# Expert weights of a MoE layer in longer contiguous runs: 16 KB and 8 KB per partition in place of 8 KB and 4 KB

**Profiler page.** The page is one execution under the profiler, slowest core; times in us unless marked ns, Lnnn a source line. Parts: engine busy times, 40 slices in busy tenths (PEclk is TensorE's granted clock), DMA queues, the critical chain, the costliest instruction groups (busy, mean ns, idle before and its releaser), DMA issues.

```text
span 1418.8 us, 18083 instructions
## 1 busy us (share of the span) xinstructions
PE 1354.0 (95%) x6392; PEld 694.5 (49%) x6392; DVE 435.9 (31%) x1164; ACT 273.9 (19%) x562; POOL 23.3 (2%) x52
## 2 busy tenths in 40 slices
PE   8999999999999999999999989999999999989998
PEld 6887777897677333333433333333333333333333
DVE  4036342545832213313222122322213222132222
ACT  4222724212313111110111101111011111101111
POOL 3000000000000000000000000000000000000000
PEclk9999999999999999999999999999999999999999
DMA  8854322113597799999999999999999999999996
GB/s 262 255 160 138 94 64 88 61 60 125 190 346 307 308 358 419 418 418 417 417 418 419 418 417 416 418 418 417 418 416 416 419 418 418 418 416 417 419 417 256
DMA packets 119369, 464.48 MB, mean 327 GB/s; under 512 B 7555, under 2 KB 43501, under 8 KB 86512
## 3 DMA queue, kind: packets, MB, share of 16 engines
q1 hardware_dynamic: 117632, 458.29, 81.5%
q0 software_dynamic: 1520, 5.40, 1.3%
q10 hardware_dynamic: 176, 0.22, 0.1%
HBM read 459.09 MB, written 5.83 MB: 328 GB/s over the span
## 4 chain that ended last, share of the span: by engine, by line
PE 57%; DMA 18%; SPq 16%; DVE 4%; ACT 2%; issue 2%; DVEq 0%; ACTq 0%
PE bank L663 53%; DMA ring<-in_w_mlp 18%; SPq L508 16%; PE bank L667 4%; DVE arena L2178 1%; DVE arena L2184 0%; DVE arena L2187 0%; DMA arena<-in_x_prompt 0%; ACT arena L1377 0%; DVE arena L2180 0%; ACT arena L1514 0%; DVE arena L2181 0%; ACT ring L1399 0%; ACT arena L1513 0%; ACT L1377 0%
## 5 line engine op out<-in xcount | busy, mean ns | idle before, releaser
L663 PE MATMUL bank<-ring,arena 128*64 128x512 f32 (+3 forms) x3272 | 720.0, 583 | 42.1 <-DMA ring<-in_w_mlp 31.5
L663 PEld LDWEIGHTS bank<-ring,arena 128*64 128x64 f32 (+2 forms) x3272 | 234.0, 138 | 481.1 <-issue 357.8
L663 PE MATMUL bank<-arena 128*128 128x264 f32 (+18 forms) x1264 | 302.6, 394 | 8.2 <-ACT arena L1377 1.7
L663 PE MATMUL bank<-arena,ring 128*128 128x264 f32 (+1 forms) x1136 | 265.7, 389 | 2.5 <-ACT ring L1399 1.2
L663 PEld LDWEIGHTS bank<-arena 128*128 128x128 f32 (+7 forms) x1264 | 172.5, 180 | 130.4 <-issue 90.4
L663 PEld LDWEIGHTS bank<-arena,ring 128*128 128x128 f32 x1136 | 211.6, 191 | 46.6 <-issue 11.3
L2166 DVE COPY arena<-bank 128x512 f32<-128x512 f32 x32 | 22.1, 692 | 548.2 <-PE bank L663 548.2
L667 PE MATMUL bank<-arena 128*128 128x128 f32 (+5 forms) x712 | 103.9, 281 | 8.1 <-DMA arena<-in_x_prompt 5.9
L667 PEld LDWEIGHTS bank<-arena 128*128 128x128 f32 (+5 forms) x712 | 79.7, 142 | 61.2 <-issue 54.3
L1654 ACT ACTIVATE arena<-bank 128x512 f32<-128x512 f32 x32 | 19.1, 597 | 411.1 <-PE bank L663 411.1
L1650 ACT ACTIVATE arena<-bank 64x512 f32<-64x512 f32 x63 | 37.3, 592 | 148.6 <-PE bank L663 147.8
(11 more groups left out here) (325 smaller groups left out, 422.8 us busy)
## 6 DMA issues: line engine op xcount, KB each, us to landing
ring<-in_w_mlp SPq DMA_DIRECT2D x381, 1024.0 KB, 21.6
ring<-in_w_in SPq DMA_DIRECT2D x25, 1024.0 KB, 5.2
ring<-in_w_branch SPq DMA_DIRECT2D x6, 1024.0 KB, 10.2
ring<-in_w_mem_kv SPq DMA_DIRECT2D x4, 1024.0 KB, 16.5
ring<-in_cache_mem_k SPq DMA_DIRECT2D x4, 1024.0 KB, 5.4
ring<-in_cache_mem_v SPq DMA_DIRECT2D x4, 1024.0 KB, 6.9
ring<-in_w_out SPq DMA_DIRECT2D x4, 1024.0 KB, 9.6
arena<-in_w_mlp SPq DMA_DIRECT2D x3, 1024.0 KB, 12.3
```

Of the source, the lines that this page charges most:

```text
L663: return nc.tensor.matmul(out, lhsT, rhs, start=start, stop=stop, skip_group_check=True)
```

**Timings so far.**

| what | value |
|---|---|
| median of 3 runs | 1419.38 us (1418.38 to 1419.42) |
| span of the profiled execution | 1418.8 us |
| TensorE (PE) busy | 1354.0 us, 95% of the span |
| VectorE, ScalarE busy | 435.9 us (31%), 273.9 us (19%) |
| weight queue (q1) | 458.29 MB, 81.5% of 16 engines' span |
| expert weight transfers | 384 of 1024 KB |
| chain that ended last | PE 57%, DMA 18%, SyncE's queue 16% |

**Computes.**

```python
def moe_ffn(x2, w_router, b_router, w_mlp1, b_mlp1, w_mlp2, b_mlp2):
    logits = x2.astype(F32) @ w_router.astype(F32) + b_router.astype(F32)
    top_val, top_idx = lax.top_k(logits, TOP_K)
    gate = jax.nn.softmax(top_val, axis=-1)
...
    def expert_block(args):
        tok, gb, e = args
        hmid = x2[tok] @ w_mlp1[e] + b_mlp1[e]          # w_mlp1[e]: 1024 x 2048
        glu = jnp.minimum(hmid[:, :D_FF], SWIGLU_LIMIT)
        lin = jnp.clip(hmid[:, D_FF:], -SWIGLU_LIMIT, SWIGLU_LIMIT)
        act = glu * jax.nn.sigmoid(SWIGLU_ALPHA * glu) * (lin + 1.0)
        y = act @ w_mlp2[e] + b_mlp2[e]                 # w_mlp2[e]: 1024 x 1024
        return y.astype(F32) * gb[:, None]
```

**Change tried.** The rows of the first matrix are dealt to partitions in pairs of neighbours: partition p holds rows 2p and 2p+1 of a group of 256, so that one transfer brings 2 MB with 16 KB in one run for each partition. The second matrix gets runs of 8 KB in the same way, in transfers of 1 MB. To match, the h2 rows are written with permuted columns when they are evicted from PSUM, and the turned hidden rows and the first bias are read with a stride of two. A pair of ring places is released and waited for together. A fourth spare place is made by moving constants and two temporaries in the arena.

```diff
-    N_SPARE = len(SPARE_FREE)
-    spare_landed = [sem(f"spare_landed{i}") for i in range(N_SPARE)]
+    N_SPARE = 4
+    spare_landed = [sem(f"spare_landed{i}") for i in range(len(SPARE_FREE))]
...
         if known == 1 and p < N_SPARE:
-            eng.wait_ge(spare_landed[p], 16)
+            if p != 1:
+                eng.wait_ge(spare_landed[max(0, p - 1)], 16)
+            return
+        if p % 2:
             return
...
-    spare = [cols(scr, 0, SLOT), cols(scr, SLOT, SLOT), cols(region_cv, 12 * T, SLOT)]
+    spare = [cols(scr, 0, 2 * SLOT), cols(region_cv, 12 * T, SLOT), arena[:, at_early:at_early + SLOT]]
...
-        w1 = A["w_mlp1"][0].rearrange("e (k p) n -> e k p n", p=P)
-        w2 = A["w_mlp2"][0].rearrange("e (j k p) n -> e j p k n", p=P, k=2)
+        w1 = A["w_mlp1"][0].rearrange("e (k p t) n -> e k p (t n)", p=P, t=2)
+        w2 = A["w_mlp2"][0].rearrange("e (j p t) n -> e j p (t n)", p=P, t=2)
 
         def load(e, p, dst, signal):
-            if p < 8:
-                src = w1[bass.ds(e, 1), p, :, :].rearrange("e p n -> p (e n)")
+
+            if p < 8 and p % 2 == 0 and dst.shape[1] == 2 * SLOT:
+                src = w1[bass.ds(e, 1), p // 2, :, :]
+            elif p < 8:
+                a = SLOT * (p % 2)
+                src = w1[bass.ds(e, 1), p // 2, :, a:a + SLOT]
             else:
-                src = w2[bass.ds(e, 1), p - 8, :, :, :].rearrange("e p k n -> p (e k) n")
-                dst = grid(dst, D)
-            sp.dma_start(dst, src).then_inc(signal, 16)
-
-        def load_expert(e, item, ps=range(SLOTS)):
+                q = p - 8
+                src = w2[bass.ds(e, 1), 2 * (q % 2) + q // 2, :, :]
+            sp.dma_start(dst, src.rearrange("e p n -> p (e n)")).then_inc(signal, 16)
+
+        def ring_place(s, p):
+
+            if p >= 8:
+                return ring[:, s, :]
+            return ring[:, s:s + 2, :].rearrange("p s n -> p (s n)")
+
+        def load_expert(e, item, ps=(0, 2, 4, 6, 8, 9, 10, 11)):
 
             for p in ps:
                 s = expert_slot(p)
                 if p < 8:
-                    sp.wait_ge(*at("mm1", item * 8 - 8 + (p + 1)))
+                    sp.wait_ge(*at("mm1", item * 8 - 8 + (p + 2)))
                 else:
                     sp.wait_ge(*at("mm2", item * 4 - 4 + (p - 7)))
-                load(e, p, ring[:, s, :], landed[s])
+                load(e, p, ring_place(s, p), landed[s])
...
-                w = expert_piece(k, known).rearrange("p (g j r n) -> p g r j n", g=2, r=2, n=P)
+                w = expert_piece(k, known)
                 for g in range(2):
                     for r in range(2):
-                        ins = mm(grid(H[g][64 * r:64 * r + 64, :], P), xg[:, k, BLK * u:BLK * u + BLK], w[:, g, r, :, :],
+                        a = D * g + 512 * r
+                        ins = mm(H[g][64 * r:64 * r + 64, :], xg[:, k, BLK * u:BLK * u + BLK], w[:, a:a + 512],
                                  start=(k == 0), stop=(k == KD - 1))
...
-                    for jj in range(2):
-                        j = 2 * half + jj
-                        ins = tr(TB[half][:, 256 * g + P * jj:256 * g + P * jj + P], h_sb[:, 512 * g + P * j:512 * g + P * j + P])
+                    for s in range(2):
+                        a = 512 * g + 256 * half + s
+                        ins = tr(TB[half][:, 256 * g + P * s:256 * g + P * s + P], h_sb[:, a:a + 255:2])
...
                     for r in range(2):
-                        ins = mm(YB[64 * r:64 * r + 64, :], act_e[:, BLK * (2 * j + k):BLK * (2 * j + k) + BLK],
+                        a = 256 * (j // 2) + P * k + BLK * (j % 2)
+                        ins = mm(YB[64 * r:64 * r + 64, :], act_e[:, a:a + BLK],
                                  ring[:, s, D * k + 512 * r:D * k + 512 * r + 512], start=(j == 0 and k == 0),
                                  stop=(j == 3 and k == 1))
...
-                fn(h2_nat[0:n, c, 512 * j:512 * j + 512], B[H2_BANKS[c][j]][0:n, :], ACT.Copy,
+                fn(h2_nat[0:n, c, 512 * j:512 * j + 512].rearrange("n (k t p) -> n k p t", t=2, p=P),
+                   B[H2_BANKS[c][j]][0:n, :].rearrange("n (k p t) -> n k p t", t=2, p=P), ACT.Copy,
```

More of the change, by code:

```diff
@@ L191, in grid @@
         return v.rearrange("p (k n) -> p k n", n=n)
[L194 to L197, removed]
+    ident, ones, tri_strict = take(P), take(P), take(P)
     slot_iota = take(P)
@@ L212, in build_program @@
     xT, hT = grid(xT_flat, T), grid(hT_flat, T)
+    at_early = top[0]
+    blk64, tri_incl, diag16 = take(P), take(P), take(P)
+    neg_dist = take(3 * P)
+    neg_dist_s = take(P)
     at_qsk = top[0]
@@ L305, in build_program @@
     N_PRE = len(pieces)
-    SPARE_FREE = [("gdn_stored", 1), ("gdn_stored", 1), ("ms_q", 1)]
+    SPARE_FREE = [("gdn_stored", 1), ("ms_q", 1), ("o_ready", 1)]
     landed_at, landed_pre = [], [0] * SLOTS
@@ L352, in expert_piece @@
         if known == 1 and p < N_SPARE:
-            return spare[p]
+            return spare[0][:, SLOT * p:SLOT * p + SLOT] if p < 2 else spare[p - 1]
         return ring[:, expert_slot(p, 2 if known is None else known), :]
@@ L427, in build_program @@
     mT = grid(cols(cv_flat, 0, KD * T), T)
-    mtmp = grid(cols(region_q, 320, 2 * T), T)
+    mtmp = grid(cols(region_mem, 0, 2 * T), T)
     sq3 = cols(region_q, 320, 4 * T)
@@ L474, in build_program @@
     put = moe(T)
-    y_e = cols(region_q, 0, 1024)
+    y_e = cols(hT_flat, 1024, 1024)
     y_out = h2_nat
@@ L514, in load_expert @@
                 if p < 8:
-                    sp.wait_ge(*at("mm1", item * 8 - 8 + (p + 1)))
+                    sp.wait_ge(*at("mm1", item * 8 - 8 + (p + 2)))
                 else:
                     sp.wait_ge(*at("mm2", item * 4 - 4 + (p - 7)))
-                load(e, p, ring[:, s, :], landed[s])
+                load(e, p, ring_place(s, p), landed[s])
         sp.wait_ge(*at("o_ready", 1))
[L522 to L525, removed]
+        for i, p in enumerate((0, 2, 3)):
+            sp.wait_ge(*at(*SPARE_FREE[i]))
+            load(1, p, spare[i], spare_landed[i])
+        for p in (0, 2, 8, 9, 10, 11, 4, 6):
             s = expert_slot(p, 0)
-            sp.wait_ge(*at(*(release[N_PRE - PRE_SLOTS + p] if p < PRE_SLOTS else ("merged", 24))))
-            load(0, p, ring[:, s, :], landed[s])
-        for p in range(N_SPARE, 8):
+            if p < PRE_SLOTS:
+                sp.wait_ge(*at(*release[N_PRE - PRE_SLOTS + p]))
+                sp.wait_ge(*at(*release[N_PRE - PRE_SLOTS + p + 1]))
+            else:
+                sp.wait_ge(*at("merged", 24))
+            load(0, p, ring_place(s, p), landed[s])
+        for p in (4, 6):
             s = expert_slot(p, 1)
-            sp.wait_ge(*at("mm1", p - N_SPARE + 1))
-            load(1, p, ring[:, s, :], landed[s])
-        for p in range(N_SPARE):
+            sp.wait_ge(*at("mm1", p - N_SPARE + 2))
+            load(1, p, ring_place(s, p), landed[s])
+        for p in (0, 2):
             s = expert_slot(p)
-            sp.wait_ge(*at("mm1", 8 - N_SPARE + p + 1))
-            load(2, p, ring[:, s, :], landed[s])
+            sp.wait_ge(*at("mm1", 8 - N_SPARE + p + 2))
+            load(2, p, ring_place(s, p), landed[s])
         load_expert(1, 1, range(8, 12))
-        load_expert(2, 2, range(N_SPARE, 12))
+        load_expert(2, 2, (4, 6, 8, 9, 10, 11))
         with sp.Fori(3, N_EXP) as e:
@@ L563, in step @@
             link(pool, "pool_step", ins)
-        step(pool.memset(arena[:, 0:6 * P], 1.0))
+        step(pool.memset(arena[:, 0:3 * P], 1.0))
         step(pool.affine_select(out=ident, in_=ident, compare_op=ALU.is_equal, fill=0.0, base=0,
@@ L569, in _ @@
         pool.nop().then_inc(sem("const_ready"), 1)
+        step(pool.memset(arena[:, at_early:at_early + 3 * P], 1.0))
         step(pool.affine_select(out=tri_incl, in_=tri_incl, compare_op=ALU.is_ge, fill=0.0, base=0,
@@ L1143, in _ @@
                 for f in range(16):
-                    ins = tr(B[7][:, 32 * f:32 * f + 32], b1_nat[0:32, P * f:P * f + P])
+                    g, J, s, r = f // 8, f // 4 % 2, f // 2 % 2, f % 2
+                    a = D * g + 512 * r + 256 * J + s
+                    ins = tr(B[7][:, 32 * f:32 * f + 32], b1_nat[0:32, a:a + 255:2])
                 ins.then_inc(sem("b1_ps"), 1)
```

**Forecast.** The weight stream was taken to bound the expert loop. From 1419 us, savings of 22 us (stream) and 2.4 us (spare place) against about 2 us of costs led to a stated 1398 us, between 1386 and 1412.

**Effect.** Run time went down by 0.98%.

The changed kernel takes 1405.09 us (median of 4 runs, 1404.77 to 1405.84) against 1419.38 us: ratio 0.9902, 95% interval 0.989 to 0.9914, so 14.3 us less. The forecast of 1398 us went the right way, and its range holds the time; it gave the change 7 us too much.

The account below looks back on a forecast made before the run.

Parts of the forecast that it names:

- 0.75 us saved per expert: Expert loop: the weights of one expert stream in 29.4 us in place of 30.1, 0.75 us less.
- 431 GB/s for 16 KB packets: Weight stream, first matrix: 12 ns fixed plus 149 ns per 4 KB gives 431 GB/s for 16 KB packets.
- 29 experts: Expert loop: the stream is saturated from about 535 to 1402 us, or 29 experts, each saving 0.75 us.
- 608 ns of the forecast: Weight stream: estimated time of one 16 KB packet per engine, 608 ns.
- TensorE's own pace: Expert loop: TensorE alone would need 27.9 us per expert, so the stream still bounds the loop.
- 22 us of the forecast: Expert loop: total saving from the faster stream, 29 x 0.75 = 22 us.
- 2.4 us for the fourth spare place: Where the queue runs dry, 440 to 480 us: one more MB lands, 1.05 MB / 431 = 2.4 us more saved.
- The costs: Coarser releases of place pairs, a permuted h2 eviction and strided transposes: about 2 us in all.
- The forecast's way to a slower time: Expert loop: 16 KB rows no faster, 2 MB waits idling TensorE 1 us more per expert, delaying refills: about 1436 us; slower 0.09.

**Why the prediction was right in direction and range, and 7 us too low.**

- **The main cause was as forecast: longer runs make the weight stream faster, and the stream sets the pace of the expert loop.** Between 700 and 1300 us the stream moved 418 GB/s before and 426 after. With the second matrix alone in 8 KB runs the kernel took 1411.69 us against 1418.52, and with the first matrix alone in 16 KB runs 1413.19. With 2 MB transfers kept and their runs cut to 8 KB it took 1412.57 us, against 1405.09 us for the whole change; so the run length brings the gain, and the size of a transfer brings none that shows: 1 MB and 2 MB transfers of 8 KB runs both moved 422 GB/s. The shorter issues of SyncE, whose share of the chain that ended last fell from 16% to 0%, do not bring it either: the share is 0% too in the kernels that took 1412.57 and 1413.19 us. The Trainium skill, "DMA: Bandwidth & Descriptors", section Bandwidth, has 341 GB/s for a transfer of 1 MB and 425 GB/s for one of 16 MB, issued from GpSimd. These traces show no such gain with size (422 GB/s at 1 MB and at 2 MB) in a queue, issued from SyncE, that has about 9 MB waiting (an estimate: 22 us from issue to landing at 422 GB/s).
- **The term mis-sized most: 0.75 us saved per expert.** It was worked out from the two rates seen before, as a fixed time per packet plus a time per byte, which gave 431 GB/s for 16 KB packets. Measured were 0.57 us (30.14 to 29.58 us per expert over ten pairs), which over the forecast's 29 experts is 5.2 us less. A 16 KB packet took 613 ns (median between 600 and 1380 us in the trace; 4 KB 162, 8 KB 313), close to the 608 ns of the forecast; but packets overlap a little, and the more so the smaller they are: the busy share of the 16 engines fell from 1.02 to 1.01. Rates, not packet times, are what counts, and slices of 1 us with only one kind of packet moved 409.6, 421.8 and 428.4 GB/s with 4, 8 and 16 KB. With these the forecast would have been 8.39/428.4 + 4.19/421.8 = 29.5 us, after 30.1.
- **The second: 29 experts.** The forecast counted what the stream saves up to its last byte. After the change TensorE last waits for the weights in the expert ahead of the last pair, at 1316.64 us of 1402.4; the 86 us behind that run at TensorE's own pace, and a faster stream changes nothing there. From 535 us to the same place in the kernel before, 1333.65 us, lie 26.5 experts: 26.5 x 0.57 = 15.1 us, in place of the 22 us of the forecast. The two traces show 14.25 us saved from the first expert's second matrix to that place (485.61 to 1333.65 us before, 482.85 to 1316.64 after).
- **The third: 2.4 us for the fourth spare place.** With this place filled only behind the first expert's weights the kernel took 1405.73 us, 0.6 us more by the medians, which the intervals do not tell from nothing. The step that failed is that a MB landed early stays ahead: the places are full again and the stream pauses until about 535 us with or without it.
- **The costs were put at 2 us in all, from no row, and came to about 1 us.** With 2 MB pieces TensorE has 3.65 us of multiplication left behind the awaited landing and not 1.94, 1.7 us more; but from that place to the end it takes 85.76 us in place of 85.15 (to the ends of the spans, 1402.4 and 1418.8), only 0.61 us more, as the kernel before waits for weights once more on the way (0.55 us at 1363.76 us). The permuted h2 eviction took 1138 ns for each instruction in place of 674, but only 0.52 us of that lies on the path: from the start of the matmuls after the output projection (447.66 us before, 446.00 after) to the first expert's (463.42 and 462.28) it is 15.76 and 16.28 us. The strided transposes make a pair that waits for no weights 55.8 us long in place of 55.6, and are hidden where the stream is the limit.
- **The sum that the traces give is 14.25 - 0.61 - 0.52 = 13.1 us.** Two runs with a mean clock of 1.0 lie 13.5 us apart, and the interval of the ratio allows 12.2 to 15.6 us. The medians, 14.3 us apart, also hold a small difference in TensorE's clock: six of seven runs of the kernel before had a mean of 0.996 or 0.997, three of four after the change 0.998. What moved the clock is not shown. The forecast's own terms, 22 + 2.4 - 2, give 1397 us and not 1398; it put both savings and the costs too high, so the costs made up for about 1 us of the miss.
- **TensorE's own pace was forecast right, and limits what is left.** In the changed kernel a pair that waits for no weights takes 55.8 us (from 537.84 to 593.62 us on the chain of waits), 27.9 us per expert as estimated, against 29.6 us at the pace of the stream.
- **The forecast's way to a slower time did not come.** Coarser refills did not starve the queue: the stream stayed at a busy share of 1.01 from 600 to 1380 us.

**What to carry to other kernels.**

When a queue of large loads is saturated, count bytes per contiguous run, not bytes per transfer: deal rows to partitions in neighbouring groups and permute the other operand once, where it is cheap. Price it by the rates of stretches that hold one size of packet, and count the gain only up to the last load that the compute engine waits for; what the stream saves behind that is worth nothing. Ask of a spare buffer whether the stream is held up by full buffers between its filling and the stretch where the stream is the limit; here it was, and the buffer brought nothing that shows.

**What the runs showed of the hardware that was not expected.**

- The rate still rises from 8 to 16 KB per run: 421.8 to 428.4 GB/s, 1.6%, after 3.0% from 4 to 8 KB (409.6), in slices of 1 us with only one kind of packet. The Trainium skill, "DMA: Bandwidth & Descriptors", section Specifications, names 435 GB/s as the ceiling of the fabric, and the mean rates of this case, 428.4 GB/s at most, stay below it.
- A ScalarE eviction of 128x512 from PSUM that reads its columns in order and writes each of two neighbours 128 elements apart took 1.14 us in place of 0.67 us. The engine's rows in the two kernels (instructions; ns shortest/median/longest; first and last start; shapes):

```profile
L1618 ACT ACTIVATE arena<-bank,arena x6: 662/674/693, 453.1 to 456.1; 128x512 f32<-128x512 f32 x4, 8x512 f32<-8x512 f32 x2
```

```profile
L1641 ACT ACTIVATE arena<-bank,arena x6: 1093/1138/1162, 451.4 to 456.2; 128x512 f32<-128x512 f32 x4, 8x512 f32<-8x512 f32 x2
```
